# Placing two RMSNorms inside the matmul loops that feed them

**Trace summary.** One profiled execution on the slowest core, in us unless ns is written; L12 is line 12 of the kernel. 1 busy time (PEld: TensorE's weight loads), 2 busy tenths in 40 slices (PEclk: granted clock), 3 DMA queues, 4 the chain that ended last, 5 costly groups with the idle time before them and its releaser, 6 DMA issues.

```text
span 1506.3 us, 19274 instructions; the slowest of 8 cores (1494.3 to 1506.3 us)
## 1 busy us (share of the span) xinstructions
PE 1158.6 (77%) x5602; PEld 524.5 (35%) x5602; DVE 592.6 (39%) x1026; ACT 775.6 (51%) x1644; POOL 71.1 (5%) x90
## 2 busy tenths in 40 slices
PE   1388747675666887889999793888999899899890
PEld 1234314333233333334444342333443344344340
DVE  2562243333533233324344246433533343353355
ACT  3443644444599999977777340354044215405460
POOL 2000000000001000000000100010010001001000
PEclk9989977889899999999999995899999999999995
DMA  8401020000101400033320940133053323304105
GB/s 158 126 0 29 1 38 1 1 1 1 30 1 33 53 1 1 1 56 29 29 20 10 170 138 0 14 36 35 1 71 29 28 34 37 35 16 49 15 1 223
DMA packets 80902, 58.46 MB, mean 39 GB/s; under 512 B 64848, under 2 KB 69360, under 8 KB 80800
## 3 DMA queue, kind: packets, MB, share of 16 engines
q0 software_dynamic: 73744, 32.05, 18.4%
q1 hardware_dynamic: 7056, 25.18, 5.1%
HBM read 80.20 MB, written 8.39 MB: 59 GB/s over the span
## 4 chain that ended last, share of the span: by engine, by line
PE 45%; ACT 23%; DVE 15%; issue 9%; DMA 7%; ACTq 1%; DVEq 1%; POOL 0%; SPq 0%; POOLq 0%
PE ps L251 39%; DMA arena<-x 4%; ACT arena L881 4%; PE ps L762 4%; DVE arena L884 4%; DVE arena L883 4%; ACT arena L882 3%; ACT arena L880 3%; ACT arena L751 2%; ACT arena L584 2%; PE ps L310 1%; DVE arena L303 1%; DMA out<-arena 1%; DVE arena L592 1%; ACT arena L581 1%
## 5 line engine op out<-in xcount | busy, mean ns | idle before, releaser
L251 PE MATMUL ps<-arena 128*128 128x512 bf16 (+4 forms) x4456 | 1044.0, 385 | 176.6 <-DVE arena L521 43.7
L251 PEld LDWEIGHTS ps<-arena 128*128 128x128 bf16 (+2 forms) x4456 | 434.6, 101 | 726.7 <-issue 302.0
L880 ACT ACTIVATE arena<-ps 128x512 f32<-128x512 f32 x88 | 52.6, 598 | 335.2 <-PE ps L251 188.2
L883 DVE TENSOR_TENSOR arena<-ps,arena 128x512 f32<-128x512 f32 x88 | 60.9, 692 | 215.5 <-ACT arena L882 215.5
L751 ACT ACTIVATE arena<-ps 128x512 bf16<-128x512 f32 (+1 forms) x320 | 136.7, 575 | 2.9 <-PE ps L251 2.8
L762 PE MATMUL ps<-arena 128*128 128x512 bf16 (+1 forms) x320 | 109.0, 364 | 31.4 <-DVE arena L753 17.4
L890 DVE TENSOR_TENSOR arena<-ps,arena 128x512 f32<-128x512 f32 x128 | 88.6, 692 | 75.9 <-PE ps L251 75.9
L310 PE MATMUL ps<-arena 128*128 128x128 bf16 x256 | 32.0, 304 | 91.1 <-DVE arena L303 91.1
L297 ACT ACTIVATE arena<-arena 128x1024 bf16<-128x1024 f32 x32 | 33.8, 1057 | 75.1 <-DVE arena L848 34.2
L881 ACT ACTIVATE arena<-arena 128x512 f32<-128x512 f32 x88 | 63.7, 724 | 8.4 <-ACT arena L880 0.4
L762 PEld LDWEIGHTS ps<-arena 128*128 128x128 bf16 x320 | 32.0, 101 | 101.5 <-issue 91.5
(11 more groups left out here) (138 smaller groups left out, 794.0 us busy)
## 6 DMA issues: line engine op xcount, KB each, us to landing
arena<-x SPq DMA_DIRECT2D x32, 512.0 KB, 4.1
out<-arena SPq DMA_DIRECT2D x16, 512.0 KB, 2.7
arena<-w_fg POOLq DMA_DIRECT2D x22, 256.0 KB, 4.2
arena<-w_fu POOLq DMA_DIRECT2D x22, 256.0 KB, 6.1
arena<-w_in POOLq DMA_DIRECT2D x16, 256.0 KB, 4.6
arena<-w_in POOLq DMA_DIRECT2D x3, 1024.0 KB, 16.3
arena<-w_fd POOLq DMA_DIRECT2D x2, 1536.0 KB, 19.5
arena<-w_fd POOLq DMA_DIRECT2D x2, 1280.0 KB, 9.9
```

What stands on the lines that cost most here:

```text
L251: ins = e.matmul(out_ap, l, rh, start=(k == 0), stop=(k == n - 1))
L880: P.act(lambda e, q=q, bg_=bg_: e.activation(out=tg[q], in_=ps[bg_], func=AF.Exp, scale=-1.0), r=[f"ps{bg_}"], w=[f"tg{q}", "mixT"])
L883: P.dve(lambda e, q=q, bg_=bg_: e.tensor_tensor(out=tt[q], in0=ps[bg_], in1=tg[q], op=ALU.mult), r=[f"ps{bg_}", f"tg{q}"], w=[f"tt{q}", "m ...
```

**Old kernel.**

- time, median of three runs: 1509.97 us
- the profiled execution's own time: 1507.79 us
- its span on the slowest core (the cores lie from 1494.3 to 1506.3 us): 1506.3 us
- TensorE busy: 1158.6 us (77%)
- ScalarE busy: 775.6 us (51%)
- VectorE busy: 592.6 us (39%)
- chain that ended last: TensorE 45%, ScalarE 23%, VectorE 15%, issue 9%, DMA 7%

**Task.**

```python
def rmsnorm(x, w):
    xf = x.astype(jnp.float32)
    y = xf * lax.rsqrt(jnp.mean(xf * xf, axis=-1, keepdims=True) + NORM_EPS)
    return (y * w.astype(jnp.float32)).astype(x.dtype)
...
    mix = jax.nn.sigmoid(gate_a) * y_a + jax.nn.sigmoid(gate_b) * y_b
    h = h + mix @ w_out[l]                  # output projection and residual
    u = rmsnorm(h, ln_ffn[l])               # FFN pre-norm
    h = h + (jax.nn.silu(u @ ffn_w_gate[l]) * (u @ ffn_w_up[l])) @ ffn_w_down[l]
return rmsnorm(h, final_norm)
```

**Change tried.**

`norm_transpose`, which looped over the tiles, becomes `make_nt`, which allocates the same buffers and returns a function for one tile. The pre-norm of tile i-1 is recorded behind the residual adds of tile i in the output projection, with PSUM banks 6 and 7 for its transposes in place of 0 and 1. In the last FFN group the final norm and the store of tile i-1 are recorded behind the adds of tile i. The mixer's input norm keeps its order.

```diff
-    def norm_transpose(src_tile_fn, dstT, gain, tagp, ntiles, load=None):
+    def make_nt(dstT, gain, tagp, ntiles, banks=(0, 1)):
         xn = [A.alloc([128, D], BF16) for _ in range(2)]
...
-        for i in range(ntiles):
+
+        def step(i, src, skeys):
             b = i % 2
-            src, skeys = src_tile_fn(i)
...
-            pb = psb[b]
+            bk = banks[b]
+            pb = psb[bk]
...
-            P.pe(tr, r=[f"{tagp}xn{b}", "ident"], w=[f"ps{b}"])
+            P.pe(tr, r=[f"{tagp}xn{b}", "ident"], w=[f"ps{bk}"])
...
+        return step
...
+    u2T = uT
+    sv_top = A.top
+    A.top = off_e2t
+    nt_v = make_nt(u2T, lnffn, "v", NT, banks=(6, 7))
+    off_e2t = A.top
+    A.top = sv_top
     for i in range(NT):
...
                   r=[f"ps{bk}", f"xt2{b}"], w=[f"h1_{i}"])
+        if i >= 1:
+            nt_v(i - 1, h1[:, i - 1, :], [f"h1_{i - 1}"])
+    nt_v(NT - 1, h1[:, NT - 1, :], [f"h1_{NT - 1}"])
...
-    def h1_tile(i):
-        return h1[:, i, :], [f"h1_{i}"]
-    norm_transpose(h1_tile, u2T, lnffn, "v", NT)
+    def final_tile(i):
+        b = i % 2
+        P.act(lambda e, i=i: e.activation(out=sqf, in_=h1[:, i, :], func=AF.Square, accum_out=ssf[:, i:i + 1]), r=[f"h1_{i}"], w=["sqf", f"ssf{i}"])
...
+        P.dve(lambda e, i=i, b=b: e.scalar_tensor_tensor(out=ot[b], in0=h1[:, i, :], scalar=rsf[:, i:i + 1], in1=fnb, op0=ALU.mult, op1=ALU.mult),
+              r=[f"h1_{i}", f"rsf{i}", "fnb"], w=[f"ot{b}"])
+        P.dma("sp", out[tl(i), :], ot[b], r=[f"ot{b}"], w=[f"out{i}"])
...
                       r=[f"ps{bk}", f"h1_{i}"], w=[f"h1_{i}"])
+            if f1 == NF and i >= 1:
+                final_tile(i - 1)
+    final_tile(NT - 1)
+    return finish(nc, st, P, out, dbg_out, A)
```

More of the change, by code:

```diff
@@ L311, in tr @@
                 return ins
-            P.pe(tr, r=[f"{tagp}xn{b}", "ident"], w=[f"ps{b}"])
+            P.pe(tr, r=[f"{tagp}xn{b}", "ident"], w=[f"ps{bk}"])
             P.dve(lambda e, pb=pb, i=i: e.tensor_tensor(out=dstT[:, :, tl(i)], in0=pb.rearrange("p (c t) -> p c t", c=8),
                                                         in1=gain[:, 0:8].unsqueeze(2).to_broadcast([128, 8, 128]), op=ALU.mult),
-                  r=[f"ps{b}", "lnmix", "lnffn"], w=[f"{tagp}T{i // 4}"])
+                  r=[f"ps{bk}", "lnmix", "lnffn"], w=[f"{tagp}T{i // 4}"])
+        return step
     epsb = A.alloc([128, 1], F32)
@@ L324, in build @@
     xt = [A.alloc([128, D], F32) for _ in range(2)]
-    def x_tile(i):
+    nt_u = make_nt(uT, lnmix, "u", NT)
+    for i in range(NT):
         b = i % 2
         P.dma("sp", xt[b], x[tl(i), :], r=[], w=[f"xt{b}"])
-        return xt[b], [f"xt{b}"]
-    norm_transpose(x_tile, uT, lnmix, "u", NT)
+        nt_u(i, xt[b], [f"xt{b}"])
     dump("uT", uT, [128, 8, T], BF16)
@@ L850, in build @@
                   r=[f"ps{bk}", f"xt2{b}"], w=[f"h1_{i}"])
+        if i >= 1:
+            nt_v(i - 1, h1[:, i - 1, :], [f"h1_{i - 1}"])
+    nt_v(NT - 1, h1[:, NT - 1, :], [f"h1_{NT - 1}"])
     dump("h1", h1, [128, NT, D], F32)
-    u2T = uT
     A.top = off_OGT
@@ L861, in build @@
     A.top = off_e2t
-    def h1_tile(i):
-        return h1[:, i, :], [f"h1_{i}"]
-    norm_transpose(h1_tile, u2T, lnffn, "v", NT)
+    def final_tile(i):
+        b = i % 2
+        P.act(lambda e, i=i: e.activation(out=sqf, in_=h1[:, i, :], func=AF.Square, accum_out=ssf[:, i:i + 1]), r=[f"h1_{i}"], w=["sqf", f"ssf{i}"])
+        P.act(lambda e, i=i: e.activation(out=lnf[:, i:i + 1], in_=ssf[:, i:i + 1], func=AF.Ln, scale=1.0 / D, bias=epsb[:, 0:1]),
+              r=[f"ssf{i}", "epsb"], w=[f"lnf{i}"])
+        P.act(lambda e, i=i: e.activation(out=rsf[:, i:i + 1], in_=lnf[:, i:i + 1], func=AF.Exp, scale=-0.5), r=[f"lnf{i}"], w=[f"rsf{i}"])
+        P.dve(lambda e, i=i, b=b: e.scalar_tensor_tensor(out=ot[b], in0=h1[:, i, :], scalar=rsf[:, i:i + 1], in1=fnb, op0=ALU.mult, op1=ALU.mult),
+              r=[f"h1_{i}", f"rsf{i}", "fnb"], w=[f"ot{b}"])
+        P.dma("sp", out[tl(i), :], ot[b], r=[f"ot{b}"], w=[f"out{i}"])
     groups = [(0, 6), (6, 12), (12, 17), (17, 22)]
@@ L892, in build, with _unused @@
                       r=[f"ps{bk}", f"h1_{i}"], w=[f"h1_{i}"])
+            if f1 == NF and i >= 1:
+                final_tile(i - 1)
+    final_tile(NT - 1)
+    return finish(nc, st, P, out, dbg_out, A)
+def _unused():
     for i in range(NT):
```

**Forecast.** TensorE with a stall in every tile was to bound the projection after x (gain 12 to 16 us), VectorE the last stretch (about 24). Together about 36 us off 1510 gave 1474 us, range 1463 to 1490.

**Effect.** Faster: a run takes 2.6% less time than it did.

| | |
|---|---|
| time, median of eight runs | 1470.79 us (1468.36 to 1471.96) |
| the kernel before in the same rounds, median of eight | 1510.31 us |
| ratio, with its 95% interval | 0.9742 (0.9729 to 0.9754) |
| profiled execution's own time, span of its slowest core | 1469.9 us, 1468.3 us |

A forecast was written before the change was run, and what follows sets the result against it.

The forecast's parts named there:

- The stall by VectorE's order: Output projection: TensorE waits 2.00 us in every tile for VectorE's scale behind the next tile's adds; a tile costs 6.13 us.
- x at the fifth tile: Output projection: the load of x still bounds tile 4's residual add; TensorE resumes near 866, eleven tiles reach about 933.
- the way to the other side: Output projection: TensorE's waits halve its granted clock, matmuls take 6.9 us a tile, 38 us more, kernel at 1512 us.
- The last stretch: From the last group's down matmuls to the end: VectorE bounds at about 2.75 us a tile, gain about 24 us.
- The sum: Whole kernel: 12 to 16 us before the FFN and about 24 at the end, together about 36 off 1510.

**Why the prediction was right.**

**Main cause of the measured outcome.** The change hides two passes behind matmuls that were there already. In the profiles the stretch from the mixing stage to the first FFN matmul went from 117.6 to 99.0 us and the stretch from the last down matmuls to the end from 76.3 to 53.3 us; the FFN between them did not move (478.1 and 479.1 us). Each half alone brought its own stretch and no other: with only the pre-norm interleaved the kernel took 1494.4 us (ratio 0.9876, its first stretch 99.3 us, its last 75.5), with only the final norm 1487.1 us (ratio 0.9814, its first stretch 115.9 us, its last 52.2).

**The stall by VectorE's order: right mechanism, wrong size.** The prediction said that the scale of a tile, recorded behind the next tile's two adds, would make TensorE wait 2.00 us in every tile, so that a tile would cost 6.13 us. It measured 1.59 us of waiting and 5.67 us a tile. The price had been read off the single place where the old kernel shows this hand-off, the end of its projection. There the add started 0.51 us after the modelled end of the last matmul (880.00 + 21.17 = 901.17), in the interleaved loop 0.09 us after it:

```profile
901.68 0.06 DVE arena L848
```

This 0.42 us is the error of the term. The place was a special one: on all eight cores the old kernel's last add came 2.15 us after the one before it, while the adds just ahead of it came 1.73 us apart, as the two adds of a tile do in the interleaved loop to its end. Why the last one was late is not shown. That the order is the cause of the stall was tested: with the scale recorded ahead of the second add, and no other engine's order changed, the wait vanished, a tile took about 4 us, and the kernel took 1450.0 to 1452.7 us (ratio 0.9602 in place of 0.9742). In the changed kernel the scale's input was ready 3.7 us before it ran, and VectorE was idle for 1.5 us of that time. The Trainium skill says the same in "PSUM — Partial Sum Buffer", section "Engine vs sequencer instructions": the queues of ScalarE, VectorE and GpSimd are strictly first in, first out; the trace agrees, with those 3.7 us beside it.

**Why it still gained.** The separate pass cost TensorE 50.7 us (from 901.2, the last projection matmul, to 951.85), a serial run of hand-offs of 3.22 us a tile. Interleaved, the norm costs a tile 1.59 + 0.61 = 2.20 us, so twelve tiles that TensorE bounds cost 26 us more than before; the first tiles wait for x anyway and take theirs nearly free, and 4.9 us are left behind the last matmul (930.91 to 935.85). By the trace the projection alone became 27 us longer (66.9 to 94.0), and the 50.7 us behind it fell to 4.9.

**x at the fifth tile: did not hold.** The prediction let the residual add of that tile stay bound by the load of x, with TensorE going on at 866, 31.7 us after the mixing stage. In the changed kernel that load had landed (864.70) before the tile's matmuls began (865.04), and the add ran straight behind them at 868.60; the load bound the third tile's add (853.85) and then no more. TensorE went on after 33.8 us, 2.1 us later than assumed. The trace shows where they went: while VectorE's adds waited for the third tile's x, TensorE idled 4.5 us until 856.22, and then the granted clock was 0.50 until about 861, so that eight transposes took 1.01 us and sixteen matmuls 5.54 us in place of 0.61 and 3.47.

**The clock: the way to the other side did not come.** The fear was that the waits in each tile would drop TensorE to half clock and the kernel would end at 1512 us. Apart from that one place, it did not: in the interleaved tiles the granted clock was 1.00, the full 2.4 GHz level, with TensorE at work for 4.1 of every 5.67 us; in the old separate pass, with 1.03 us of transposes in 3.22 us, it was 0.53, near the 1.2 GHz level. Eight transposes fell from 1.03 to 0.61 us; all sixteen tiles' transposes together took 15.8 us before and 10.1 us after. These 5.7 us are a share of the first stretch's gain, not the whole, and the prediction had them without saying so: its 0.67 us for eight transposes came from the one place of the old pass that still ran near full clock.

**The last stretch: right.** Forecast was that VectorE, with two adds and one scale, would bound each tile at 2.66 us, 2.75 with gaps, that the tiles would end 45 us after the first down matmul, and that a gain of 24 us would be left. It measured 2.66 us, 45.3 us (1415.07 to 1460.38) and 23.0 us. With the gain vector's multiplication left out, VectorE's step fell from 1.28 to 0.75 us and the stretch from 53.3 to 46.0 us, so VectorE was the bound and not the stores. The Trainium skill ("VectorE: DVE Perf Modes", section "The perf-mode tier table (the rule you actually need)") gives a tensor_scalar on fp32 in SBUF twice the plain rate; the trace goes that way without reaching two: 748 ns for the tensor_scalar against 1276 ns for the scalar_tensor_tensor on the same tile, a factor of 1.7.

**The sum.** 36 us had been forecast; 39.5 us were measured by the medians (1510.31 - 1470.79), 39.0 by the ratio. Part of this closeness is errors that cancel. On the traced cores the FFN began 99.0 us after the mixing stage where 102 to 106 had been forecast: eleven tiles cheaper by 0.46 us are 5.1 us, against which the late start stands with 2.1. The first stretch so gained 18.6 us by the two traces and 16.3 in the mean of the cores, where 12 to 16 had been forecast and the sum of 36 took the lower end; the last gained 23.0 and 21.8 where 24 had been forecast. The two traces' stretches add up to 18.6 - 1.0 + 23.0 = 40.6 us, but their spans differ by 38.0: the mixing stage, which the change leaves alone, ended 2.6 us later on the core traced of the changed kernel. In "Perfetto Trace Analysis", section "Optimization Strategy", the Trainium skill says that stretches with different busiest engines may gain by being interleaved; the trace agrees, with 18.6 and 23.0 us here.

**What to carry to other kernels.**

Hiding a pass behind matmuls is worth the pass less what the interleaving adds to each tile, and that is read from the order of every engine's queue: ask what stands directly ahead of the instruction that the busy engine waits for. Here the same operations, with one recorded a place earlier on VectorE, were worth another 19 us. And take a tile's hand-off price from several places of a trace, not one: the steady loop of the old kernel already had the shorter one (adds 1.73 us apart, against 2.15 at its end). Compare all cores, too: the slowest core alone made the first stretch's gain 18.6 us where the mean of the cores was 16.3.

**What the runs showed of the hardware that was not expected.**

A wait of 1.59 us in every 5.67 us left TensorE's granted clock at 1.00, while the pass that it replaced had 0.53. Single longer waits did cost something. After 4.5 us of idling for x in the changed kernel the clock was 0.50, the 1.2 GHz level, from 856.2 to 861.0 us. After about 5 us of idling ahead of the last group's down matmuls it was 0.50 in both kernels (1415.1 to 1421.0 us, and 1430.1 to 1436.0 before the change) and 0.99 behind that: the first adds came 2.20 us apart (1417.47 and 1419.67; 1432.46 and 1434.66), those of the next tile 1.08 us (1421.53 and 1422.61).
